# Narrow expert items of a mixture-of-experts stage: down products as three half-precision passes in place of one full-precision product

### Which function is being tuned?

```python
gu = x_blk @ w_gate_up[e] + b_gate_up[e]          # (n, 1024) @ (1024, 2048)
g = jnp.minimum(gu[:, :D_EXPERT], SWIGLU_LIMIT)
u = jnp.clip(gu[:, D_EXPERT:], -SWIGLU_LIMIT, SWIGLU_LIMIT)
act = (u + 1.0) * (g * jax.nn.sigmoid(SWIGLU_ALPHA * g))
return act @ w_down[e] + b_down[e]                # (n, 1024) @ (1024, 1024)
```

### Which lines change?

The constant `HALVES` is 96 in place of 128. `halves(w)` then holds for every width of the list.

```diff
 WIDTHS = (256, 192, 184, 176, 168, 160, 152, 144, 136, 128, 112, 96)
 NV = len(WIDTHS)
-HALVES = 128
+HALVES = 96
```

### What did one profiled run look like?

One profiled execution on the slowest core, in us unless ns is written; L12 is line 12 of the kernel. 1 busy time (PEld: TensorE's weight loads), 2 busy tenths in 40 slices (PEclk: granted clock), 3 DMA queues, 4 the chain that ended last, 5 costly groups with the idle time before them and its releaser, 6 DMA issues.

```text
span 1890.9 us, 54214 instructions
## 1 busy us (share of the span) xinstructions
PE 1792.1 (95%) x21982; PEld 1645.4 (87%) x21982; DVE 1427.3 (75%) x2714; ACT 1252.4 (66%) x1661; POOL 429.0 (23%) x304
## 2 busy tenths in 40 slices
PE   8999988988987999999999999999999999999996
PEld 7777765667866999999999999998999899999996
DVE  5553647765357888888888889999999977767755
ACT  6565337873114777777777888778887876657654
POOL 4000000001003111111112322323233334434433
PEclk9999999999987999999999999999999999999998
DMA  5211001004539889999999999999999999999993
GB/s 152 56 45 45 23 28 41 1 1 151 175 120 346 287 297 306 307 308 328 321 323 321 335 327 345 324 349 341 352 366 351 359 357 372 373 375 375 367 374 111
DMA packets 251409, 479.08 MB, mean 253 GB/s; under 512 B 17312, under 2 KB 38096, under 8 KB 251264
## 3 DMA queue, kind: packets, MB, share of 16 engines
q1 hardware_dynamic: 231040, 443.59, 64.8%
q0 software_dynamic: 20256, 33.94, 8.2%
HBM read 466.96 MB, written 47.19 MB: 272 GB/s over the span
## 4 chain that ended last, share of the span: by engine, by line
PE 40%; DVE 11%; issue 11%; ACT 6%; DVEq 0%; ACTq 0%; POOLq 0%; POOL 0%
PE E_p_d L2200 6%; DVE E_w_lo L1984 6%; PE E_p_g L2188 4%; PE E_p_g L2190 4%; PE E_p_g L2191 4%; PE E_p_u L2190 4%; PE E_p_u L2188 4%; PE E_p_u L2191 4%; PE E_p_d L2188 3%; PE E_p_d L2191 3%; PE E_p_d L2190 3%; ACT E_w_hi L1862 3%; DVE E_up L2042 2%; PE E_p_t L2146 2%; PE E_p_t L2161 2%
## 5 line engine op out<-in xcount | busy, mean ns | idle before, releaser
L1984 DVE SCALAR_TENSOR_TENSOR E_w_lo<-E_w_st,E_w_hi 128x2048 f16<-128x2048 f32 x348 | 794.8, 2284 | 28.8 <-ACT E_w_hi L1862 27.4
L1862 ACT ACTIVATE E_w_hi<-E_w_st 128x2048 f16<-128x2048 f32 x348 | 661.4, 1906 | 25.4 <-PEq L1326 24.2
L2188 PE MATMUL E_p_g<-E_x_hi,E_w_hi 128*128 128x128 f16 (+9 forms) x2048 | 368.7, 223 | 4.2 <-DVE E_w_lo L1984 4.0
L2190 PE MATMUL E_p_g<-E_x_lo,E_w_hi 128*128 128x128 f16 (+9 forms) x2048 | 368.6, 223 | 1.5 <-issue 1.5
L2188 PE MATMUL E_p_u<-E_x_hi,E_w_hi 128*128 128x128 f16 (+9 forms) x2048 | 366.9, 222 | 2.1 <-DVE E_w_lo L1984 2.1
L2191 PE MATMUL E_p_g<-E_x_hi,E_w_lo 128*128 128x128 f16 (+9 forms) x2048 | 368.6, 223 | 0.0
L2190 PE MATMUL E_p_u<-E_x_lo,E_w_hi 128*128 128x128 f16 (+9 forms) x2048 | 366.8, 222 | 0.0
L2191 PE MATMUL E_p_u<-E_x_hi,E_w_lo 128*128 128x128 f16 (+9 forms) x2048 | 366.8, 222 | 0.0
L2188 PE MATMUL E_p_d<-E_a_hi,E_w_hi 128*128 128x128 f16 (+7 forms) x1408 | 280.1, 230 | 21.8 <-DVE E_a_lo L2059 17.9
L2190 PE MATMUL E_p_d<-E_a_lo,E_w_hi 128*128 128x128 f16 (+7 forms) x1408 | 280.1, 230 | 0.0
L2191 PE MATMUL E_p_d<-E_a_hi,E_w_lo 128*128 128x128 f16 (+7 forms) x1408 | 280.0, 230 | 0.0
(11 more groups left out here) (408 smaller groups left out, 3293.3 us busy)
## 6 DMA issues: line engine op xcount, KB each, us to landing
E_w_st<-in_w_gate_up SPq DMA_DIRECT2D x130, 2048.0 KB, 10.8
E_w_st<-in_w_down SPq DMA_DIRECT2D x64, 2048.0 KB, 10.8
A_w_st<-in_w_in SPq DMA_DIRECT2D x20, 512.0 KB, 3.9
A_x_rows<-in_x SPq DMA_DIRECT2D x8, 512.0 KB, 8.0
C_x_res<-in_x SPq DMA_DIRECT2D x8, 512.0 KB, 4.6
x_rows<-C_x SPq DMA_DIRECT2D x8, 512.0 KB, 5.1
out<-C_x SPq DMA_DIRECT2D x8, 512.0 KB, 5.9
h_rows<-C_h SPq DMA_DIRECT2D x8, 512.0 KB, 4.4
```

The source lines that it names most:

```text
L1862: act.activation(w_hi[r][:], staged(c), ACT.Copy, scale=SW).then_inc(hi_s if c < NG else down_hi_s, 1)
L1984: dve.scalar_tensor_tensor(out=w_lo[r][:], in0=staged(c), scalar=SW, in1=w_hi[r][:], op0=ALU.mult, op1=ALU.subtract, accum_out=total[:, c: ...
L2188: pe.matmul(o_, wh, hi[:, k, 0:w], start=h == 0 and k == 0, stop=False, skip_group_check=True)
L2190: pe.matmul(o_, wh, lo[:, k, 0:w], start=False, stop=False, skip_group_check=True)
```

### What were the times without the change?

| what | value |
|---|---|
| time, median of 3 runs | 1895.47 us (1894.23 to 1898.2) |
| span of the profiled execution | 1890.9 us |
| TensorE, VectorE, ScalarE busy in it | 95%, 75%, 66% |
| float32 down matmuls (line 2200) | 150.2 us busy, 1540.3 to 1874.8 us |
| items of 112 and of 96 columns | 5 and 5, the last ten of 32 |
| period of the items of 96 columns, in the chain of waits (1725.10, 1760.25, 1795.40 us) | 35.15 us |
| the last float32 down product starts, the span ends | 1874.9 us, 1890.9 us |

### Did it help?

Slower: a run takes 0.81% more time than it did.

| | before | after |
|---|---|---|
| time, median of 4 runs | 1894.85 us (1894.2 to 1898.2) | 1909.95 us (1906.44 to 1913.7) |
| ratio | | 1.0081, 95% interval 1.006 to 1.0101 |
| span of the profiled execution | 1890.9 us | 1904.7 us |
| TensorE, VectorE, ScalarE busy in it | 1792.1, 1427.3, 1252.4 us | 1751.7, 1528.7, 1334.5 us |

The change makes the kernel 0.8% slower: 15 us in the medians, 13.8 us between the two profiled executions. TensorE is busy 40 us less, VectorE 101 us and ScalarE 82 us more. The four runs of the changed kernel lie in two pairs, 1906.4 and 1906.5 us with a mean granted TensorE clock of 0.970 and 0.971, and 1913.4 and 1913.7 us with 0.963 and 0.966.

What follows compares the result with a forecast made beforehand. The bound of the ten narrow items was to move from TensorE to VectorE: 1.3 us more each, 13 us, less about 1 us at the last item, plus 1 or 2 us for the clock, giving 1908 us, 1900 to 1917.

Steps and rivals of the forecast that it cites:

- TensorE sets the pace before: In the 112- and 96-column items: TensorE busy 35.96 of 36 us; full-precision products 15 us each, three half-precision passes some 9.
- VectorE gains four splits of 2.286 us and small work: In each narrow item: four weight splits, 9.1 us, with small work some 11 us, added to 25.84, about 37 us.
- An item costs what a 128-column item costs: Ten narrow items: 37.82 us less 0.7 or 1.4 us gives 37.1 and 36.4 us, 1.3 us more each.
- ScalarE stays below the bound: In the narrow items: ScalarE, busy 23.28 of 36 us before, stays below VectorE; no size given for after.
- The load queue is no new bound: In the narrow items: the load queue waits on split tiles as in the wide items; no time added.
- The last item gives back about 1 us: At the end of the kernel: the last item ends on its shorter down products, giving back about 1 us.
- In all 13 us: Over the ten narrow items: 1.3 us more for each, 13 us in sum.
- TensorE may be granted a lower clock: TensorE, idle more often, may get a lower clock in places, for 1 or 2 us more.
- The way to the other side: Narrow items: VectorE's work packs tighter, 6 us off each gives 1836 us, partial hiding some 1885; faster had chance 0.04.

### Why was the prediction right but for the end of the kernel?

The main cause of the measured outcome, shown: the change moved the bound of the ten narrow items from TensorE to VectorE, which needs longer. Of 36 us, TensorE was busy 35.96 and VectorE 25.84 before; after, VectorE is busy 34.6 of 36 us at both widths. An item takes 1.4 us longer, and from the first narrow item to the end the profiled execution takes 386.3 us in place of 369.8. With the down splits of VectorE alone cut to an eighth, the time fell from 1909.95 to 1888.25 us; with those of ScalarE alone cut in the same way it was 1906.35 us, with one of the three down passes taken off TensorE 1912.39 us, and with fewer weight bytes loaded 1910.43 us.

- **TensorE sets the pace before; a float32 product costs 15 us an item and three passes some 9.** The cost is right: in an item of 96 columns at a full clock TensorE's busy time went from 33.58 to 27.78 us, and none of these 5.8 us was to be had. The pace is right at 112 columns, where the prediction's row is from and the chain of waits of before is TensorE's all through. At 96 columns it is TensorE's only in part: the kernel before has TensorE busy 33.58 of 35.15 us, and for the first 24.6 us of an item the chain goes mostly by VectorE's splits, with TensorE's down products behind them.
- **VectorE gains four splits of 2.286 us and small work, 11 us in all, and comes to some 37 us.** A little too high: it gained 101.4 us over ten items, 10.1 us each, and is busy 35.8 us in an item of 112 columns and 35.2 us in one of 96. The rest of the period, some 1.3 us, is idle time, part of it waits for ScalarE. The forecast didn't rest on the 37 us, since it took the period of the wider items.
- **An item costs what a 128-column item costs, less the small operations that shrink with the width: 37.1 and 36.4 us.** Right to 0.2 us: 37.2 and 36.5 us, that is 1.4 us more each. A neighbouring stage that already ran the new path was the best instrument. The weight split, 2048 elements a partition, took 2284 ns at every width, so the period shrinks only by 0.7 us from 112 to 96 columns. That of the path that was given up shrank no more (35.83 to 35.15 us), and the loss is nearly the same at both widths.
- **ScalarE stays below the bound.** Right: 30.1 to 30.8 of 36 us, and taking 6.0 us an item off it left most of the items at 37.15 and 36.50 us.
- **The load queue is no new bound.** Right: with about 0.3 of an item's weight bytes not loaded, the kernel took 1910.43 us, as without that.
- **The last item gives back about 1 us.** Wrong, and the step that failed. With its 1.3 us for an item, this made the last one 0.3 us longer, but the end of the kernel got 4.3 us longer (54.1 us from the last item's table load to the end, where it was 49.8 us). The prediction looked at the shorter down products and not at what VectorE and ScalarE do beside them: in the new path the four splits for a next item, which doesn't exist here, stand among and behind the last down products. VectorE ends its splits at 1888.6 us and writes the last rows of the result from 1890.29 us on, and the transposes that these rows are read from wait 2.00 us for ScalarE. How the 4.3 us divide between the two engines isn't shown. With the new path at 112 columns alone, so that the last item was on the old one, the end took 49.85 us.
- **In all 13 us, and 1 or 2 for the clock: 1908 us.** The measured median is 1909.95 us, and part of that nearness is luck. In the profiled executions the narrow items and the end cost 16.4 us, and 2.6 us of it are hidden by a lead from a part of the kernel that the change doesn't touch.
- **TensorE may be granted a lower clock, 1 or 2 us.** The clock did fall: TensorE waits for VectorE between its products, and in windows of 36 us the mean granted clock was 0.91 to 0.95, where it had been 1.00 in all narrow items, so that the engine was at the lower of its two levels (1.2 and 2.4 GHz) for a part of them. But the cost was small in the profiled execution: items of 112 columns at 0.91 took 37.15 and 37.31 us, and those at 0.95 to 1.00 took 37.15 to 37.34. Over the four runs the size isn't settled; two of them are 7 us longer than the other two with a mean clock of 0.963 and 0.966 in place of 0.970 and 0.971, and they have no profile. The Trainium skill, in "TensorE: Matmul & The Clock Gate", Part 1, holds that the half-rate clock is the default and activity is what releases it. By that rule a TensorE with less to do may fall back; these windows agree, and so does the kernel with one of the three down passes left out, with 0.90 from 1500 to 1860 us against 0.95 in the changed kernel.
- **The way to the other side: TensorE's 6 us an item count in full, and the time is 1836 us.** This had a mechanism missing. Even with 7 us of VectorE's work removed from each narrow item the time was 1888.25 us, because an item's weights came in at a rate of 367 to 378 GB/s, and 12.6 MB of weights with some 0.5 MB of rows need about 35 us at that rate (13.1 MB by 375 GB/s, an estimate; that the queue held these items shows in its loads, of which one took 4.8 us to be issued in place of 0.37). The kernel before, with 35.15 us an item of 96 columns at 368 to 376 GB/s, was already near that rate. With VectorE relieved and fewer weights loaded too, it went on to 1872.3 us. The load rate of before was in the profile, 375 GB/s, and the prediction asked only whether the load queue would be a new bound, not what it would hold a faster item to. The Trainium skill, in "DMA: Bandwidth & Descriptors", section "Measured", gives 425 GB/s for a 16 MB transfer of a core that is alone; no run here came above 378 GB/s over 35 us of these items, with loads of 2 MB one behind the other, so the measured rate is the one to plan with.

### What carries over to other kernels?

Where a loop body is built for several sizes, the stage that already takes the path tells what the others will cost: take its period, and subtract only what shrinks with the size. A change that trades matmul time for splits on other engines pays only while the matmul stays the longest of the engines, and the price of a split doesn't depend on the number of columns it serves, so it can lose, as it did here at 112 and 96, by nearly the same 1.4 us an item. Whether it gains at 128 and more no run here shows. Before a saving is counted in full, find the next floor (here bytes of an item by the rate already seen), and look at what an engine still prepares for an item that never comes, since at the end of a kernel that work is in nobody's shadow.

### What did the runs show of the hardware?

- A full load path shows itself in the issuing queue. With VectorE relieved, a 2 MB load took 4.8 us (median) to be issued and 20.4 us to land, at 367 to 378 GB/s; with the queue waiting for VectorE it was 0.37 and 10.7 us at about 360 GB/s, hardly a lower rate. The waits of the engines hardly tell: "issue" and the splits of the other engine take the blame, and in 310 us of the narrow items only 15.6 us of waits were put down to the loads.
- TensorE with less work was granted less clock, and it cost next to nothing where another engine set the pace. With 64 of 192 down matmuls an item left out, the granted clock was 0.90 from 1500 to 1860 us, where it had been 0.95, and the time from the first narrow item to the end was 387.3 us in place of 386.3.
- Two profiled executions can differ by up to 8 us in a stretch of 1520 us that no edit touched (1518.45 to 1526.60 us). A change of a few us is read better from one piece at the start of the changed stage to the end than from the whole time.
